# Experts run by routed token group, with the weights as the moving operand and six load slots

### What is the reference?

```
p_group = softmax(t @ w_rg + b_rg)                   # t: 256 x 1024, 4 groups
g_idx, p_g = argmax(p_group), p_group[g_idx]
p_exp = softmax((t @ w_re + b_re)[group g_idx])      # 4 experts of the group
top_p, top_i = top_k(p_exp, 2);  top_p /= sum(top_p)
combine = one_hot(g_idx) * p_g * (top_p at top_i)    # 256 x 4 x 4, 2 of 16 are not 0
for gi in range(4):                                  # every group: 4 experts, each 1024 -> 256 -> 1024
    act = silu(t @ w_gate[gi]) * (t @ w_up[gi]) * combine[:, gi]
    y = y + act @ w_down[gi]
x = x + y
```

### What was edited?

- **Routing first.** While b_out runs, PE turns the finished tiles of x to token-major (`turn_tokens`) and multiplies them with the router's weights (`route`), whose columns were multiplied by the norm's gain in advance. ACT and DVE make high and low parts of the token-major rows. The normalised copy of x is not made any more for this stage; the root scales later results.
- **Places.** From the best group of each token, PE makes a running count (`rank`), and DVE compares it with a table of 0 to 511 (iota), which gives a 0/1 matrix of tokens by places: 4 groups of 128 places, and a fifth pass of 128 for the tokens beyond 128 of a group that is overfull.
- **Gather.** PE multiplies the token rows by that matrix (`gather`): tokens of a group stand together, feature-major, times the gain.
- **Experts.** 20 runs (5 passes of 4 experts). A run is 4 units of gate and up weights (both side by side, 512 columns) and 2 of down weights, all by `streamed`, with the 128 gathered tokens stationary. The inner values come out token-major, are turned (`turn_inner`), split and multiplied by the down units one run later (`expert_order`). The casts of all 120 units are ACT's.
- **Scatter.** The passes' sums, token-major, are stationary, and the turned place matrix moves; this brings the result back to x's layout.
- **Loads.** Raw slots 4 and 5 lie in buffers that are free in this stage. For the fifth pass SP reads the group's number from SBUF once and forms the addresses with it.
- Several semaphores of other stages are merged into shared counts (desc_in, bands_in and w_small_in into attn_b_in, for one), so that the new ones fit. POOL loads iota and the ple table as soon as the merge stage is done.

The diff, cut to its core (eight columns of indentation taken off inside the program builder):

```diff
-N_EXPERTS = 16
-EXP_TILES = N_EXPERTS * 2
+N_GROUPS, PER_GROUP = 4, 4
+PASSES = N_GROUPS + 1
+RUNS = PASSES * PER_GROUP
+EXP_UNITS = 6
+SLOT_COLS = N_GROUPS * P
 EPS = 1e-6
 NEG = -1e30
 UNIT = 8 * P
 SLOTS = 4
+RAW = 6
 LOOK = 3
-GATES_FIRST = 8
...
-    ("exp_up", 64, UNIT, (16, 16, 16, 16)), ("exp_down", 32, UNIT, (2, 2, 2, 2)),
+    ("exp", EXP_UNITS * RUNS, UNIT, (2, 2, 2, 2)),
...
+def expert_order():
+    order = []
+    for n in range(RUNS + 1):
+        order += [("up", n, j) for j in range(4) if n < RUNS]
+        order += [("down", n - 1, j) for j in range(2) if n]
+    return order
...
-    holder, loads, plan = [None] * SLOTS, [0] * SLOTS, {}
+    holder, loads, plan = [None] * RAW, [0] * SLOTS + [1] * (RAW - SLOTS), {}
     for name, j in load_order():
         if name == "mod":
     slots = (2 + j % 2,)
+        elif name == "exp":
+    slots = (expert_slot(j),)
...
+def turn_behind(n):
+    return EXP_AT["up", n + 1, 1] if n + 1 < RUNS else EXP_AT["down", n - 1, 1]
+JOB_BEHIND = {EXP_AT["up", 2 * q, 2]: q for q in range(1, 6)}
...
+    cast_high("exp", 3)
+    for k in range(KT):
+        act.wait_ge(S("gather_full"), k + 1)
+        act.activation(R(E_GH, KT, SLOT_COLS)[:, k], gather_bank(k), ACT.Copy, scale=gain_of(k)).then_inc(S("gathered_hi"), 1)
...
+    act.wait_ge(S("routed"), SCALED)
+    for v in range(3, COUNT["exp"]):
+        kind, n, j = EXP_ORDER[v]
+        if kind == "up" and j == 3:
+            act.wait_ge(units_done, FIRST["exp"] + v + 1)
+            act.activation(gbuf[n % 2][:, 0:SEQ], lin[:, n % 2, 0:SEQ], ACT.Silu, scale=slot_scalars[:, n // PER_GROUP, 4:5])\
+                .then_inc(S("inner_gate"), 1)
+        for m in range(RUNS):
+            if turn_behind(m) == v:
+                act.wait_ge(S("inner_turned"), m + 1)
+                act.activation(inner_parts(0), lin[:, 2, 0:2 * P], ACT.Copy).then_inc(S("inner_hi"), 1)
...
+        if kind == "down" and n % PER_GROUP == PER_GROUP - 1 and j == 1:
+            q = n // PER_GROUP
+            act.wait_ge(units_done, FIRST["exp"] + v + 1)
+            for nb in range(2):
+                act.activation(expert_out(q, 0)[:, 512 * nb:512 * (nb + 1)], pair[q % 2][:, nb], ACT.Copy).then_inc(S("out_hi"), 1)
+        if v + LOOK + 1 < COUNT["exp"]:
+            cast_high("exp", v + LOOK + 1)
...
+    def low_gathered(k):
+        dve.wait_ge(S("gathered_hi"), k + 1)
+        dve.scalar_tensor_tensor(R(E_GH + 4096, KT, SLOT_COLS)[:, k], gather_bank(k), gain_of(k),
+                                 R(E_GH, KT, SLOT_COLS)[:, k].bitcast(F32), ALU.mult, ALU.subtract).then_inc(S("gathered"), 1)
...
+    low_tokens(dve, 1)
+    norm_mean("moe")
+    low_tokens(dve, 2, (0,))
...
+    one_hot(r_hot, group_desc).then_inc(S("routed"), 1)
     dve.tensor_tensor(r_exp, gl, b4(gmax), ALU.subtract).then_inc(S("router_step"), 1)
-    split("exp_up", 1, 1)
-    split("exp_up", 1, 2)
-    dve.wait_ge(S("router_exp"), 1)
-    link(dve.tensor_reduce(gsum, r_exp, AX.X, ALU.add))
+    low_tokens(dve, 2, (1,))
+    dve.wait_ge(S("routed"), HOT)
+    dve.wait_ge(S("router_full"), RANKED)
+    link(dve.tensor_tensor(view(hit, (2, 4)), r_hot, view(rank[:, 0:8], (2, 4)), ALU.mult))
+    link(dve.tensor_reduce(nth, view(hit, (2, 4)), AX.X, ALU.add))
+    dve.tensor_scalar(over, nth, P + 0.5, 4096.0, ALU.is_gt, ALU.mult)
+    link(dve.scalar_tensor_tensor(place, group_desc, -float(P), nth, ALU.mult, ALU.add))
+    link(dve.scalar_tensor_tensor(place, over, SLOT_COLS - 1.0, place, ALU.add, ALU.add))
+    dve.wait_ge(S("tables_in"), 80)
+    for tt in range(QT):
+        dve.tensor_scalar(R(E_G, 640 * QT)[:, 640 * tt:640 * tt + SLOT_COLS], iota, place[:, tt:tt + 1], None, ALU.is_equal)\
+            .then_inc(S("routed"), 1)
+    link(dve.tensor_scalar(over_place, nth, P + 1.0, None, ALU.subtract))
+    for tt in range(QT):
+        dve.tensor_scalar(places(tt, N_GROUPS), iota[:, 0:P], over_place[:, tt:tt + 1], None, ALU.is_equal).then_inc(S("routed"), 1)
+    split_ahead("b_out", KT - 1)
...
+    beside = {0: chosen_logits, 1: best_expert, 2: second_expert, 4: weigh_experts, 6: overfull_group, 7: scalars}
+    for k in range(KT):
+        low_gathered(k)
+        if k in beside:
+            beside[k]()
+        if k in (3, 5, 7):
+            v = {3: 3, 5: 4, 7: 5}[k]
+            split("exp", v // 4, v % 4)
+    split("exp", 1, 2)
+    for v in range(3, COUNT["exp"]):
+        kind, n, j = EXP_ORDER[v]
+        if kind == "up" and j == 3:
+            dve.wait_ge(S("inner_gate"), n + 1)
+            dve.scalar_tensor_tensor(gbuf[n % 2][:, SEQ:TOK], lin[:, n % 2, SEQ:TOK],
+                                     slot_rows[:, n // PER_GROUP, n % PER_GROUP:n % PER_GROUP + 1], gbuf[n % 2][:, 0:SEQ],
+                                     ALU.mult, ALU.mult).then_inc(S("inner_made"), 1)
+        for m in range(RUNS):
+            if turn_behind(m) == v:
+                dve.wait_ge(S("inner_hi"), m + 1)
+                dve.tensor_tensor(inner_parts(1), lin[:, 2, 0:2 * P], inner_parts(0).bitcast(F32), ALU.subtract)\
+                    .then_inc(S("inner_parted"), 1)
...
+                dve.wait_ge(S("out_hi"), 2 * q + nb + 1)
+                dve.tensor_tensor(expert_out(q, 1)[:, c], pair[q % 2][:, nb], expert_out(q, 0)[:, c].bitcast(F32), ALU.subtract)\
+                    .then_inc(S("out_parted"), 1)
+        if v + LOOK + 1 < COUNT["exp"] + LOOK:
+            split_ahead("exp", v + 1)
...
+        if SLOTS <= v < RAW:
+            sp.wait_ge(S("ob_ready"), 4)
+        if q < N_GROUPS:
+            src = dram["w_exp"][EXP_UNITS * PER_GROUP * q + at]
+        else:
+            if group is None:
+                sp.wait_ge(S("routed"), OVERFULL)
+                group = sp.value_load(overfull[0:1, 0:1], min_val=0, max_val=N_GROUPS - 1)
+            src = dram["w_exp"][bass.ds(group * (EXP_UNITS * PER_GROUP) + at, 1)].rearrange("a p n -> p (a n)")
+        sp.dma_start(raw[slot], src).then_inc(raw_loaded[slot], 16)
...
+    def turn_tokens(d):
+        pe.wait_ge(lin_read[d % 4], READS["b_out"][d % 4] + d // 4 + 1)
+        if d in (4, 6):
+            pe.wait_ge(S("tokens_ready"), QT if d == 4 else 2 * QT)
+        for tt in range(QT):
+            ins = pe.transpose(token_bank(tt)[:, d % 4 * P:(d % 4 + 1) * P], x[:, d, tt * P:(tt + 1) * P], ident)
+        if d + 1 in [b for _, b in TOKEN_PARTS]:
+            ins.then_inc(S("tokens_turned"), 1)
...
+    def choose_experts():
+        n, sq = NORMS["moe"][0], squares_of("moe")
+        def add_up(k):
+            for c in range(QT):
+                ins = pe.matmul(sum_cols[:, c:c + 1], sq[:, k, c * P:(c + 1) * P], ones[:, 0:1], start=k == c == 0,
+                                stop=(k, c) == (KT - 1, QT - 1))
+            return ins
+        pe.wait_ge(S("squares_added"), len(FIRST_ADDS) + 6 * n)
+        add_up(0)
+        turn_tokens(KT - 1)
+        pe.wait_ge(S("last_squared"), steps_before(n))
+        add_up(KT - 1).then_inc(S("sums_done"), 1)
+        route(KT - 1)
+        keep_busy("exp", 8)
+        pe.wait_ge(S("routed"), HOT)
+        utri = delta_table(0)
+        pe.matmul(rank[:, 0:4], utri, r_hot[:, 0], start=True, stop=True)
+        pe.matmul(rank[:, 4:8], ones, r_hot[:, 0], start=True, stop=False)
+        pe.matmul(rank[:, 4:8], utri, r_hot[:, 1], start=False, stop=True)
+        pe.matmul(rank[:, 8:12], ones, r_hot[:, 0], start=True, stop=False)
+        pe.matmul(rank[:, 8:12], ones, r_hot[:, 1], start=False, stop=True).then_inc(S("router_full"), 1)
+        keep_busy("exp", 8)
+    def gather(k):
+        if k == 0:
+            pe.wait_ge(S("tokens_ready"), 3 * QT)
+            pe.wait_ge(S("routed"), PLACED)
+        if k >= 3:
+            pe.wait_ge(S("gathered"), k - 2)
+        for v in range(2):
+            for tt in range(QT):
+                ins = pe.matmul(gather_bank(k), tokens(v, tt)[:, k * P:(k + 1) * P], R(E_G, 640 * QT)[:, 640 * tt:640 * tt + SLOT_COLS],
+                                start=v == tt == 0, stop=v == tt == 1)
+        ins.then_inc(S("gather_full"), 1)
...
+            pe.wait_ge(S("places_turned"), 3) if q == 4 else pe.wait_ge(S("gathered"), KT + 4)
+            for k in range(4 * q - 16, 4 * q - 12):
+                for v in range(2):
+                    for tt in range(QT):
+                        ins = pe.matmul(lin[:, 3, P * (k % 4):P * (k % 4 + 1)], tokens(v, tt)[:, k * P:(k + 1) * P],
+                                        places(tt, N_GROUPS), start=v == tt == 0, stop=v == tt == 1)
+        ins.then_inc(S("gather_full"), 1)
...
+        c = 512 * (k % 2)
+        ins = streamed(lin[:, n % 2], slot, c, c + 512, gathered(0, k, p), gathered(1, k, p), k == 0, k == KT - 1)
+        if k % 2:
+            ins.then_inc(units_done, 1)
+    def turn_inner(n):
+        pe.wait_ge(S("inner_made"), n + 1)
+        if n:
+            pe.wait_ge(S("inner_parted"), n)
+        for kk in range(2):
```

(40 more changed lines are left out.)

### What does the profiler show before the change?

One profiled execution on the slowest core, in us unless ns is written; L12 is line 12 of the kernel. 1 busy time (PEld: TensorE's weight loads), 2 busy tenths in 40 slices (PEclk: granted clock), 3 DMA queues, 4 the chain that ended last, 5 costly groups with the idle time before them and its releaser, 6 DMA issues.

```text
span 2401.8 us, 37112 instructions
## 1 busy us (share of the span) xinstructions
PE 2377.3 (99%) x14230; PEld 2064.5 (86%) x14230; DVE 1779.3 (74%) x2880; ACT 618.2 (26%) x1217; POOL 5.1 (0%) x12
## 2 busy tenths in 40 slices
PE   9999999999999999999999999999999999999999
PEld 6888889868888888888888879889899999998888
DVE  6888877356877767887666758788688766888886
ACT  4000002162111001111000444512257533325403
POOL 0000000000000000000000000000000000000000
PEclk9999999999999999999999999999999999999999
DMA  7555555301444443455455315555543322455663
GB/s 295 174 163 180 169 177 198 110 10 53 158 148 140 145 152 115 156 168 178 162 182 166 94 62 166 188 190 180 166 141 106 115 71 80 158 168 187 189 197 130
DMA packets 98601, 359.50 MB, mean 150 GB/s; under 512 B 10928, under 2 KB 12208, under 8 KB 97200
## 3 DMA queue, kind: packets, MB, share of 16 engines
q1 hardware_dynamic: 97696, 351.42, 45.0%
q0 software_dynamic: 784, 6.44, 0.7%
HBM read 356.77 MB, written 1.05 MB: 149 GB/s over the span
## 4 chain that ended last, share of the span: by engine, by line
PE 94%; DVE 3%; ACT 1%; issue 1%; DMA 0%; DVEq 0%; SPq 0%; ACTq 0%
PE lin L2316 20%; PE lin L2318 20%; PE lin L2317 20%; PE lin L2329 9%; PE lin L2327 6%; PE pair L2689 2%; PE lin L2716 1%; PE lin L2325 1%; PE lin L2335 1%; PE lin L2337 1%; PE lin L2336 1%; PE lin L2701 1%; PE lin L2483 1%; PE pair L3124 1%; PE pair L3140 1%
## 5 line engine op out<-in xcount | busy, mean ns | idle before, releaser
L2316 PE MATMUL lin<-h_all,whi 128*128 128x512 f32 (+1 forms) x1904 | 663.5, 348 | 1.4 <-ACT work L1536 0.9
L1596 DVE TENSOR_TENSOR wlo<-raw_all,whi 128x1024 fp32r<-128x1024 f32 (+1 forms) x525 | 630.8, 1202 | 43.9 <-ACT whi L1334 15.5
L2317 PE MATMUL lin<-h_all,whi 128*128 128x512 f32 (+1 forms) x1904 | 656.4, 345 | 0.0
L2318 PE MATMUL lin<-h_all,wlo 128*128 128x512 f32 (+1 forms) x1904 | 656.3, 345 | 0.0
L2316 PEld LDWEIGHTS lin<-h_all,whi 128*128 128x128 f32 x1904 | 360.1, 189 | 49.7 <-issue 5.0
L2317 PEld LDWEIGHTS lin<-h_all,whi 128*128 128x128 f32 x1904 | 360.3, 189 | 43.4
L2318 PEld LDWEIGHTS lin<-h_all,wlo 128*128 128x128 f32 x1904 | 360.1, 189 | 43.7
L1595 DVE CAST whi<-raw_all 128x1024 fp32r<-128x1024 f32 (+2 forms) x389 | 262.4, 675 | 140.2 <-PE lin L2318 93.7
L2055 DVE CUSTOM_DVE_ANT_0 std_all<-raw_all,cond_rows 128x1024 f32<-128x1024 f32 x224 | 273.6, 1221 | 3.3
L2316 PE MATMUL lin<-a_all,whi 128*128 128x512 f32 (+1 forms) x716 | 253.6, 354 | 1.4 <-DVE a_all L993 1.0
L2317 PE MATMUL lin<-a_all,whi 128*128 128x512 f32 (+1 forms) x716 | 252.4, 353 | 0.0
(11 more groups left out here) (441 smaller groups left out, 2983.0 us busy)
## 6 DMA issues: line engine op xcount, KB each, us to landing
raw_all<-w_up SPq DMA_DIRECT2D x176, 512.0 KB, 4.0
raw_all<-w_mod SPq DMA_DIRECT2D x128, 512.0 KB, 3.4
raw_all<-w_down SPq DMA_DIRECT2D x64, 512.0 KB, 4.1
raw_all<-w_exp_up SPq DMA_DIRECT2D x64, 512.0 KB, 3.4
raw_all<-w_exp_down SPq DMA_DIRECT2D x32, 512.0 KB, 4.2
raw_all<-w_down SPq DMA_DIRECT2D x32, 384.0 KB, 3.6
raw_all<-w_b_qk SPq DMA_DIRECT2D x24, 512.0 KB, 3.7
raw_all<-w_b_conv SPq DMA_DIRECT2D x24, 512.0 KB, 3.3
```

What stands on the lines that cost most here:

```text
L1596: dve.tensor_tensor(wlo[s][:, 0:n], r[:, 0:n], whi[s][:, 0:n].bitcast(F32), ALU.subtract)\
L2316: pe.matmul(out_, a, hi[n], start=start and n == 0, stop=False)
L2317: pe.matmul(out_, a, lo[n], start=False, stop=False)
L2318: ins = pe.matmul(out_, b, hi[n], start=False, stop=stop and n == len(cols) - 1)
```

### How long did it take before?

| what | value |
|---|---|
| median of 3 runs | 2403.62 us (2403.06 to 2403.74) |
| span of the profiled execution | 2401.8 us |
| PE busy | 2377.3 us, 14230 products |
| DVE busy | 1779.3 us, 2880 instructions |
| ACT busy | 618.2 us, 1217 instructions |
| moved by DMA | 359.50 MB, mean 150 GB/s |
| experts, first load issued to last | 2066.8 to 2346.5 us |

### Faster or slower?

The kernel now needs 2.8% less time.

The changed kernel takes 2336.1 us (median of 4 runs, 2335.8 to 2340.6), the kernel before 2403.7 us (4 runs): a ratio of 0.972, 95% interval 0.9708 to 0.9732, 67.6 us less. The forecast was 2331.4 us, 4.7 us too low, and inside its range. The profiled execution is the slowest of the four: span 2338.8 us, time 2340.6 us, mean granted clock 0.995. Its rows are therefore some 4.5 us dearer than the median; where, the experiments show.

A forecast was written before the change was run, and what follows sets the result against it. PE was taken to bound the expert stage, before and after. Five parts sum to 230.3 us against 302.5, 72.2 us less, giving a span of 2329.6 and a time of 2331.4 us; range 2318 to 2360.

The forecast's parts named there:

- The frame: Stretch from b_out's additions to x to the experts' last addition, 302.5 us before; everything outside it was to cost nothing.
- Part 1: Rest of b_out, with seven tiles turned and routed inside it and a 1.5 us wait: 21.4 us.
- Part 2: Choice of experts, from norm through one-hot, rank and place to first gather, a chain with nothing beside it: 8.6 us.
- Part 3: Gathers 2 to 8 beside the first expert run, DVE last: 13.1 us, bounds 10.6 and 17.
- Part 4: Remaining 116 expert units, with turns, fifth-pass gather, scatter and 3.0 us of hand-overs: 178.2 us.
- Part 5: The scatter's end, a chain of additions 1.32 us apart with ACT's squares: 9.0 us.
- Slots: Expert load buffers: six leave 6.1 us for a reload of 3.4 plus 0.4 us, four only 3.3.
- Rates: Engine times per run of 6 units: PE 8.6 us with turns, DMA 8.1, DVE 7.9, ACT 6.7.
- (a): Rival: hand-overs between engines bound the expert runs, 9.3 us a run, 14 us more, 2345 us; chance 0.20.
- (b): Rival: DMA bounds the expert runs at 311 GB/s, 10.1 us a run, 26 us more, 2357 us; chance 0.14.
- (c): Rival: PE's clock at the lower level in expert runs, 7.0 us more a run, 2471 us; chance 0.04.
- (e): Rival: products pack tighter than in b_v, so DVE paces expert runs at 7.9 us, 2315 us; chance 0.03.

The follow-up runs named there:

- e2: Changed kernel without both groups of 8 keep_busy products in the choice of experts; 2335.4 us, ratio 0.9713 to the kernel before.
- e12: Changed kernel with the fifth pass's loads at a fixed address of group 1, not read from a register; 2334.5 us, ratio 0.9714 to the kernel before.
- e3: Changed kernel with high and low parts of token tiles 4 and 5 made early, not behind all additions; 2332.1 us, ratio 0.970 to the kernel before.
- e8: Changed kernel without the low-part weight product in nearly all expert units, and with DVE's subtraction halved; 2320.9 us, one execution.
- run 0: Not a follow-up kernel: the first of the 20 expert runs of 6 units inside the kernel, beside which gathers 2 to 8 stand; no time of its own given.
- e7: Changed kernel without the low-part weight product in nearly all expert units, and with expert loads halved; 2323.4 us, one execution.
- e4: Changed kernel with the edits of e2 and e3 together: no keep_busy in the choice, early parts of tiles 4 and 5; 2333.5 us, ratio 0.9706.
- e9: e3 with DVE's cast and subtraction of a ple unit moved behind the last run's low part; 2332.8 us, ratio 0.9702 to the kernel before.

### Why was the prediction right, and where it was not?

- **The frame.** "What lies outside of it is as before" failed by 5.2 us in this trace. The 1.7 us ahead of it are the spread of executions: that first addition starts anywhere between 2064.2 and 2067.6 us over the traces of kernels whose code is the same up to there. The 3.5 us behind are caused by the change. Twelve products of ple stand behind the sums of squares, and these now wait for the chain of additions. PE's row:

```profile
2300.20 1.02 PE L2604 MATMUL pair<-base,work 128*128 128x1 f32 x4 [2.73 <-DVE work L1996]
```

  Before, exp_down's products ran nearly to the end of the additions. In e2, whose last addition ends at 2297.69 us, the clock stayed at 1.00 here:

```profile
2298.00:2302.00 4.00, 4.00 (x35) 3.92 (x35) 2.04 (x5) 2.31 (x7) 0.00 (x0) 1.00 0.02 4
```

  Its stretch to the end was 35.7 us, 0.9 over before; at the lower level (the last of the windows above) it is 38.3. So 0.9 us is the order and 2.6 the clock. In all twelve other traces of the changed kernel and its variants the clock fell here; the stretch was 37.1 to 37.3 us in seven of them and 38.3 to 38.7 in five.
- **Part 1** nearly right, 0.9 us over: the seven tiles cost 4.0 us on top of the old 16.6, not 4.7.
- **Part 2** is the step that failed, 8.7 us too small. "A chain with nothing beside it" left out that the turn of tile 6 is queued ahead of the sums, behind parts that DVE makes last: 1.8 us (e12 against e3). The clock took 5.9 us (e12 against the first trace). The forecast named keep_busy at 0.43 us as worth up to 2 us, but thought of these 16 products alone; turns, routing, sums and rank run at the lower level too. The last 1.0 us (9.6 against 8.6, e3) are not taken apart further; one wait of the kind that the sum of steps leaves out is DVE's for the rank in e3:

```profile
2089.64 0.16 DVE L1200 TENSOR_TENSOR small<-small,pair 128x8 f32<-128x8 f32 x1 [1.03 <-PE pair L3112]
```

  The compare was 0.44 us where 0.6 was taken.
- **Part 3** right.
- **Part 4** 3.8 us over, by one size. The streamed product is 0.227 us apart here (25 distances from 2122.22 to 2127.89 us), not the 0.233 of b_v: 696 products make 4.0 us. The other terms, the hand-overs' 3.0 us among them, miss by 0.2 us in sum; singly they were not measured.

```profile
2122.22 0.39 PE L2539 MATMUL lin<-wlo,a_all 128*128 128x512 f32 x1
...
2127.89 0.39 PE L2540 MATMUL lin<-whi,a_all 128*128 128x512 f32 x1
```

- **Part 5** right: 9.1 us, additions 1.31 us apart.

```profile
2298.76 0.41 DVE L2084 TENSOR_TENSOR x<-lin,x 128x256 f32<-128x256 f32 x1
...
2300.07 0.42 DVE L2084 TENSOR_TENSOR x<-lin,x 128x256 f32<-128x256 f32 x1
```

- **Slots.** "The extra slots are a must" holds, 37 us with four and 14 with five; the landing is 5.4 us and not 3.4, and the slack 0.5 to 0.7 us and not 2.3.
- **Rates.** DVE at 7.9 us a run was exact (7.90), DMA at 8.1 close (7.86), PE 8.4 where 8.6 stood.
- **Rivals.** (a) falls: from 2117 us to the end of the last run but one PE waits for nobody on the wait view, though ACT's casts wait 10.3 us in sum for loads. (b) falls: 368 GB/s were drawn and 394 are there, not 311. The Trainium skill ("DMA: Bandwidth & Descriptors", section Where 436 GB/s comes from) has about 358 GB/s for loads from HBM; e8's 394 over 40 us is above it on this single core, and the measurement decides. (c) priced the clock per run, and from run 0 on no window of the changed kernel's trace was low until the end of the stage; what fell was ahead of it and behind it. (e) falls: 0.227 us a product, and even where that bound is taken away (e7) DVE's 7.9 us gives 2323 us, not 2315. The Trainium skill's 131 ns ("TensorE: Matmul & The Clock Gate", section Back-to-back issue gap) is not borne out: no such stream shown here packs tighter than 0.227 us.

The errors of this trace, +8.7 (choice) and +3.5 (behind), -0.9, -0.2, -3.8 and +0.1, and +1.7 for the start, give its 9.2 us over the forecast's span of 2329.6; 4.5 of them are this execution's distance from the median. What bounds the stage and what a run costs was foreseen; that the sum came within 4.7 us of the median is in part luck. With the product's price as measured, 4.0 us less, the same sum would have missed by 8.7 us.

### What carries over to other kernels?

When PE's share of a stage falls, list the rates of all four engines before trusting the gain: here they lay at 8.4, 7.9, 7.9 and about 7 us, and taking a third of PE's products away gave 6 us of 53. In a chain between two dense stages, look in PE's queue for the narrow step that waits for somebody's last work, and price the whole chain at the lower clock as well: the 2.2 us wait cost 1.8 us by itself, and the clock, full through the choice in all three traces without that wait (with keep_busy) and in one of eight with it, up to 5.9 us more. Then look at what comes behind: where the choice was freed of its wait, some 2 us of the gain were lost again to a later fall of the clock. A buffer ring is sized with the landing time at the new rate (5.4 us), not with that of the old stage (3.4 us).

### What did the runs show that was not expected?

- With more loads under way each lands later: 4.6, 5.2 and 5.4 us with four, five and six slots at 290, 330 and 355 GB/s.
- The same kernel spreads over 8 us (2332.9 to 2340.7), the kernel before over 2.6 us (2403.1 to 2405.7): the changed kernel has starved stretches in which the clock falls in some executions and not in others.
- The keep_busy groups cost the choice 1.5 us or save it 2.2 us, by the level at which they run (e2, e4), and from addition to addition the traces without them are the shorter ones both times (210.7 against 213.7 and 213.0 us, 206.1 against 207.7 to 208.8, e9 207.6).
